# Token blocks on GpSimd's queue, key transposes by DMA and a fifth projection bank in a gated linear recurrence layer

## The edit

Token blocks after the first are loaded by GpSimd, in the same queue as the weights, at fixed jobs (`load_at`). SyncE issues, for each job, a transposing DMA from the keys to `kts`, which has three buffers; TensorE's transposes and VectorE's copies go. A block's transposes come one job later (`xT_at`), its squares stay in their job, or begin earlier for the last. The value projection alternates between two banks, the context's transposes take two or three jobs, and half of the backward weights go to another buffer. In the second stage the freed bank joins the projection's ring, and `gate_bc` is loaded there.

```diff
-        xT_at = {p: 2 + 4 * (p - 1) if p < 8 else 28 for p in range(1, NPREP)}
...
-            sq_at[p] = [xT_at[p] - 3 + i // 2 for i in range(prep_tiles[p])]
-        sq_at[7] = [xT_at[7] - 3] * 2
-        sq_at[8] = [25, 25, 27, 27]
+        xT_at = {p: 3 + 4 * (p - 1) if p < 8 else 29 for p in range(1, NPREP)}
+        xT_per = {p: 2 if p < 7 else 4 if p == 7 else 3 for p in range(1, NPREP)}
+        sq_at = {p: [xT_at[p] - 4 + i // 2 for i in range(prep_tiles[p])] for p in range(1, NPREP)}
+        sq_at[1] = [0, 0, 0, 0]
         rstd_at = {p: max(sq_at[p]) for p in sq_at}
+
+        load_at = {3: 1, 4: 6, 5: 10, 6: 14, 7: 18, 8: 22}
...
             load_ss(0)
             load_ss(1)
             load_ss(2)
-            load_xt(0)
             load_ss(3)
+            load_xt(e, 0)
+            load_ss(4)
+            load_xt(e, 1)
+            load_ss(5)
...
+            for n in range(NJ):
+                N = jobs[n][3]
+                e.wait_ge(S["v_kh"], n + 1)
+                if n >= 3:
+                    e.wait_ge(S["p_P"], n - 2)
+                e.dma_start(out=kts[n % 3][:, 0:N // 128, :], in_=khat[n % 3][:, 0:N], transpose=True).then_inc(S[f"d_kP{n % 3}"], 16)
...
         def job_outer(e, n):
             h, d, hT, N, k, own = jobs[n]
-            e.wait_ge(S["v_kt"], n + 1)
+            e.wait_ge(S[f"d_kP{n % 3}"], 16 * (n // 3 + 1))
...
-                if n >= 2:
-                    job_keysT(e, n - 2)
...
-            for i in range(2):
-                squares(1, i)
...
-                if n >= 3:
-                    keys_copy(n - 3)
...
-            e.wait_ge(S["p_ada"], KD - 4)
+            def load_block(p):
+                for i in range(prep_tiles[p]):
+                    load_xt(e, tile0[p] + i)
+            e.wait_ge(S["p_ada"], KD - 2)
             load_pa(0)
             scale(0)
+            e.wait_ge(S["p_ada"], KD - 1)
+            load_pa(1)
+            load_block(1)
             e.wait_ge(S["p_ada"], KD)
-            load_pa(1)
             load_pa(2)
+            load_block(2)
...
                 if n + 3 < NH:
                     load_pa(n + 3)
...
+                for p in load_at:
+                    if load_at[p] == n:
+                        load_block(p)
...
         def take_bank(e, kind, i):
             r = ring_at[(kind, i)]
-            if r >= 4:
-                was, idx = ring[r - 4]
+            if r == 4:
+                e.wait_ge(S["v_S"], 1)
+            if r >= 5:
+                was, idx = ring[r - 5]
                 e.wait_ge(S[freed_by[was]], idx + 1)
-            return PRJ[r % 4]
+            return PRJ[r % 5]
```

More of the change, by code:

```diff
@@ L56, in build @@
     with ExitStack() as es:
-        names = """d_lbl d_misc d_fw d_c d_ss0 d_ss1 d_ss2 d_ss3 d_ga d_gb d_ktF d_ktG d_x0 d_x1 d_x2 d_x3 d_x4 d_x5 d_x6 d_x7 d_x8 d_x9 d_x10 d_x11 d_sa0 d_sa1 d_sa2 d_sa3
-            d_pa0 d_pa1 d_pa2 d_pa3 d_pa4 d_pa5 d_pa6 d_pa7 d_zb
+        names = """d_lbl d_misc d_misc2 d_fw d_c d_ss0 d_ss1 d_ss2 d_ss3 d_ga d_gb d_ktF d_ktG d_kP0 d_kP1 d_kP2 d_x0 d_x1 d_x2 d_x3 d_x4 d_x5 d_x6 d_x7 d_x8 d_x9 d_x10 d_x11 d_y0 d_y1 d_y2 d_y3 d_sa0 d_sa1 d_sa2 d_sa3
+            d_pa0 d_pa1 d_pa2 d_pa3 d_pa4 d_pa5 d_pa6 d_pa7 d_zb0 d_zb1
             d_wh0 d_wh1 d_wc0 d_wc1 d_wo0 d_wo1 d_wo2 d_wo3 d_xr0 d_xr1 d_xr2 d_out0 d_out1 d_out2
             g_const g_ones v_lb a_lb a_c v_c p_ada v_row p_mT v_mod a_sqx a_ln a_rstd g_xs p_xT a_ev v_ev
-            p_z a_sg p_v v_v a_f v_E g_cy v_kh p_kT v_kt p_P v_S v_rep p_ga v_gate
+            p_z a_sg p_v v_v a_f v_E g_cy v_kh p_P v_S v_rep p_ga v_gate
             p_gt p_g p_z0 p_z1 p_q p_h p_v2 p_cg p_one p_bg p_PF p_PG p_AT p_o p_out
@@ L96, in build @@
         junk = sb(stP, "junk", [128, D], BF16)
-        khat = [sb(stP, f"khat{i}", [128, 512], BF16) for i in range(3)]
+        khat = [sb(stP, f"khat{i}", [128, 512], BF16) for i in range(2)]
         kts = [sb(stP, f"kts{i}", [128, 4, 128], BF16) for i in range(2)]
-        vt2 = sb(stP, "vt2", [128, 4, 128], BF16)
+        gb16 = gate_bc[:].bitcast(BF16)
+        vt2 = gb16[:, 0:512].rearrange("p (a b) -> p a b", b=128)
+        khat.append(gb16[:, 512:1024])
+        kts.append(gb16[:, 1024:1536].rearrange("p (a b) -> p a b", b=128))
         carry = sb(stP, "carry", [128, NH])
@@ L105, in build @@
         ones512 = W[:, 3076:3332].bitcast(BF16)
-        vt = [W[:, 3332 + 256 * i:3588 + 256 * i].bitcast(BF16).rearrange("p (a b) -> p a b", b=128) for i in range(2)] + [vt2[:]]
-        wzb = W[:, 4 * D:8 * D].bitcast(BF16).rearrange("p (h j c) -> p h j c", h=NH, j=KD)
+        vt = [W[:, 3332 + 256 * i:3588 + 256 * i].bitcast(BF16).rearrange("p (a b) -> p a b", b=128) for i in range(2)] + [vt2]
+        wzb_sb = [W[:, 6 * D:8 * D].bitcast(BF16), hTp[0][:].rearrange("p j t -> p (j t)")]
+        wzb = [w.rearrange("p (h j c) -> p h j c", h=4, j=KD) for w in wzb_sb]
         preps = [("pre", 3), ("pre", 2), ("own", 3), ("pre", 1), ("own", 2), ("pre", 0), ("own", 1), ("ctx", 0), ("own", 0)]
@@ L118, in build @@
         set_of = {0: [0, 1, 2, 3], 1: [4, 5, 6, 7], 2: [8, 9, 10, 11], 3: [0, 1, 2, 3], 4: [4, 5, 6, 7], 5: [8, 9, 10, 11],
-                  6: [0, 1, 2, 3], 7: [4, 5], 8: [6, 7, 0, 1]}
+                  6: [0, 1, 2, 3], 7: [4, 5], 8: [6, 7, 8, 9]}
         home = [set_of[p][i] for p in range(NPREP) for i in range(prep_tiles[p])]
         PREP_W = 5
-        nth_at = [home[:xi + 1].count(home[xi]) for xi in range(NT)]
+        nth_at = [1 if xi < 4 else home[4:xi + 1].count(home[xi]) for xi in range(NT)]
         last_at = [max([prep_of[y] for y in range(xi) if home[y] == home[xi]], default=-1) for xi in range(NT)]
-        xT_at = {p: 2 + 4 * (p - 1) if p < 8 else 28 for p in range(1, NPREP)}
-        sq_at = {}
-        for p in range(1, NPREP):
-            sq_at[p] = [xT_at[p] - 3 + i // 2 for i in range(prep_tiles[p])]
-        sq_at[7] = [xT_at[7] - 3] * 2
-        sq_at[8] = [25, 25, 27, 27]
+        xT_at = {p: 3 + 4 * (p - 1) if p < 8 else 29 for p in range(1, NPREP)}
+        xT_per = {p: 2 if p < 7 else 4 if p == 7 else 3 for p in range(1, NPREP)}
+        sq_at = {p: [xT_at[p] - 4 + i // 2 for i in range(prep_tiles[p])] for p in range(1, NPREP)}
+        sq_at[1] = [0, 0, 0, 0]
         rstd_at = {p: max(sq_at[p]) for p in sq_at}
+        load_at = {3: 1, 4: 6, 5: 10, 6: 14, 7: 18, 8: 22}
         ssq = sb(stP, "ssq", [128, NT]); rstd = sb(stP, "rstd", [128, NT])
@@ L158, in xT_groups @@
             for p in range(1, NPREP):
-                per = 4 if preps[p][0] == "ctx" else 2
-                out += [(p, j) for j in range(KD) if xT_at[p] + j // per == n]
+                out += [(p, j) for j in range(KD) if xT_at[p] + j // xT_per[p] == n]
             return out
@@ L185, in build, with load_xt @@
         mrow = W[0:2, 0:2 * D]
+        def load_xt(e, xi):
+            p = prep_of[xi]
+            kind, b = preps[p]
+            xd = {"pre": x_pre, "own": x_own, "ctx": x_ctx}[kind]
+            row = (4 * b + xi - tile0[p]) * 128
+            if last_at[xi] >= 0:
+                e.wait_ge(S["p_xT"], KD * (last_at[xi] + 1))
+            elif home[xi] >= NXT:
+                e.wait_ge(S["p_ada"], KD)
+            e.dma_start(out=homes[home[xi]], in_=xd[row:row + 128, :]).then_inc(S[f"d_y{xi}" if xi < 4 else f"d_x{home[xi]}"], 16)
         def stageP_sp(e):
@@ L197, in load_ss @@
                     e.dma_start(out=wss[c % 4], in_=wss_d[c, :, :]).then_inc(S[f"d_ss{c % 4}"], 16)
[L199 to L208, removed]
             load_ss(0)
@@ L211, in stageP_sp @@
             load_ss(2)
-            load_xt(0)
             load_ss(3)
+            load_xt(e, 0)
+            load_ss(4)
+            load_xt(e, 1)
+            load_ss(5)
             e.dma_start(out=lbl[:].rearrange("p a b c -> p (a b c)"), in_=lbl_d[:, :]).then_inc(S["d_lbl"], 16)
-            e.dma_start(out=onw[:], in_=onw_d[:, :]).then_inc(S["d_misc"], 16)
-            e.dma_start(out=convw[:].rearrange("p a b -> p (a b)"), in_=convw_d[:, :]).then_inc(S["d_misc"], 16)
             e.dma_start(out=normw[:], in_=normw_d[:, :]).then_inc(S["d_misc"], 16)
             e.dma_start(out=badafm[:], in_=badafm_d[:, :]).then_inc(S["d_misc"], 16)
[L219 to L236, removed]
+            load_xt(e, 2)
+            load_ss(6)
+            load_xt(e, 3)
+            load_ss(7)
+            e.dma_start(out=onw[:], in_=onw_d[:, :]).then_inc(S["d_misc2"], 16)
+            e.dma_start(out=convw[:].rearrange("p a b -> p (a b)"), in_=convw_d[:, :]).then_inc(S["d_misc2"], 16)
+            for n in range(NJ):
[4 more added lines that the diff above has]
+                e.dma_start(out=kts[n % 3][:, 0:N // 128, :], in_=khat[n % 3][:, 0:N], transpose=True).then_inc(S[f"d_kP{n % 3}"], 16)
         def job_outer(e, n):
             h, d, hT, N, k, own = jobs[n]
-            e.wait_ge(S["v_kt"], n + 1)
+            e.wait_ge(S[f"d_kP{n % 3}"], 16 * (n // 3 + 1))
             e.wait_ge(S["v_v"], vidx(n) + 1)
```

(56 more changed lines are left out.)

## The program it belongs to

```python
h = rmsnorm(x, norm_w) * (1 + scale) + shift
p = h @ w_in
# recurrence, by head:  f = lb + (1 - lb) * sigmoid(z),  k = 1 - f
# S_t = diag(f_t) S_{t-1} + k_t v_t^T,   o_t = S_t^T q_t     (both directions)
y = concat(rmsnorm(o) * onorm * silu(g), bg * conv3(cg * h_cv) * silu(gate)) @ w_out
out = rmsnorm(x + gate * y, final_norm_w)
```

## The kernel as it stood

| What | Value |
|---|---|
| median of 3 runs | 1003.8 us (1002.1 to 1005.19) |
| profiled execution | 1001.74 us, span of the slowest core 1000.7 us |
| PE busy over the span | 932.1 us (93%) |
| PE busy, 100 to 200 us | 22.67 to 22.69 of each 25 us |
| PE busy, 350 to 950 us | 589.65 of 600 us |
| DMA share, 0 to 75 us | 0.86, 0.92, 1.02 |
| DMA share, 200 to 225 us | 0.95 |
| scaling of two consecutive blocks begins | 133.71 and 157.22 us, four jobs apart |

### Its profile

How to read it: one execution, slowest core, us unless ns; L and a number is a source line. 1 busy time by engine, 2 the same in 40 slices (tenths; PEclk the granted TensorE clock), 3 DMA queues, 4 the chain that set the end, 5 groups by cost and what they waited for, 6 DMA issues and landing times.

```text
span 1000.7 us, 22191 instructions; the slowest of 8 cores (995.4 to 1000.7 us)
## 1 busy us (share of the span) xinstructions
PE 932.1 (93%) x6880; PEld 541.1 (54%) x6880; DVE 671.6 (67%) x1188; ACT 555.9 (56%) x920; POOL 400.1 (40%) x549
## 2 busy tenths in 40 slices
PE   6779999979989999999999999999999999799996
PEld 1157777757745545555555555555555555344442
DVE  0046766656865668888888888888888888534533
ACT  1266766673455546666766666666666666312222
POOL 0223222320013236455464555546455464434342
PEclk9889999998999999999999999999999999899999
DMA  8997265390050015216025134043043035624442
GB/s 259 288 238 164 86 134 132 54 169 2 2 173 7 7 22 79 39 22 111 13 36 92 18 61 68 17 65 59 18 70 54 17 65 90 142 85 142 144 148 105
DMA packets 63122, 87.47 MB, mean 87 GB/s; under 512 B 37536, under 2 KB 37536, under 8 KB 62112
## 3 DMA queue, kind: packets, MB, share of 16 engines
q1 hardware_dynamic: 48208, 56.69, 19.6%
q0 software_dynamic: 14800, 29.36, 18.4%
HBM read 98.62 MB, written 8.39 MB: 107 GB/s over the span
## 4 chain that ended last, share of the span: by engine, by line
PE 84%; POOL 4%; ACT 3%; DMA 3%; issue 2%; DVE 2%; SPq 1%; ACTq 0%; DVEq 0%; POOLq 0%
PE pb L639 44%; PE pb L780 11%; PE pb L748 6%; PE pb L321 5%; PE pb L303 4%; PE pb L254 2%; POOL s_xt L479 2%; PE pb L264 2%; DMA s_W<-w_ss 2%; PE pb L668 1%; PE pb L632 1%; DMA s_wpa<-w_pa 1%; ACT s_junk L337 1%; PE pb L657 1%; POOL s_W L479 1%
## 5 line engine op out<-in xcount | busy, mean ns | idle before, releaser
L639 PE MATMUL pb<-s_hT_own,s_wc 128*128 128x512 bf16 x1024 | 238.8, 381 | 1.8 <-DVE s_gate_bc L988 1.8
L639 PE MATMUL pb<-s_hT_own,s_wh 128*128 128x512 bf16 x1024 | 235.8, 379 | 0.0
L639 PEld LDWEIGHTS pb<-s_hT_own,s_wc 128*128 128x128 bf16 x1024 | 98.0, 98 | 109.8 <-issue 6.4
L639 PEld LDWEIGHTS pb<-s_hT_own,s_wh 128*128 128x128 bf16 x1024 | 97.7, 98 | 106.7
L1183 POOL TENSOR_SCALAR s_acc<-s_u,s_convw 128x512 f32<-128x512 f32 x32 | 22.9, 716 | 183.3 <-PE pb L692 170.3
L780 PE MATMUL pb<-s_hT_own,s_ymixT 128*128 128x512 bf16 x384 | 89.5, 382 | 2.0 <-POOL s_ymixT L1140 0.9
L321 PE MATMUL pb<-s_wpa,s_hTp 128*128 128x128 bf16 x1024 | 69.6, 232 | 0.0
L303 PE MATMUL pb<-s_hTp,s_wpa 128*128 128x512 bf16 x256 | 62.3, 387 | 7.2 <-DMA s_wpa<-w_pa 7.1
L1115 POOL TENSOR_SCALAR s_SpF<-s_UF,s_rF 128x128 bf16<-128x128 f32 x120 | 44.7, 373 | 58.4 <-DVE s_UF L926 55.9
L321 PEld LDWEIGHTS pb<-s_wpa,s_hTp 128*128 128x128 bf16 x1024 | 67.1, 105 | 1.2 <-issue 0.6
L748 PEld LDWEIGHTS pb<-s_wh,s_hT_own 128*128 128x128 bf16 x1024 | 60.9, 99 | 11.4 <-issue 4.1
(11 more groups left out here) (159 smaller groups left out, 1871.3 us busy)
## 6 DMA issues: line engine op xcount, KB each, us to landing
s_wh<-w_hd POOLq DMA_DIRECT2D x8, 1280.0 KB, 12.2
s_wc<-w_cv POOLq DMA_DIRECT2D x8, 1024.0 KB, 10.2
s_W<-w_ss SPq DMA_DIRECT2D x7, 1024.0 KB, 16.6
s_xt<-x_pre SPq DMA_DIRECT2D x12, 512.0 KB, 17.3
s_xt<-x_own SPq DMA_DIRECT2D x12, 512.0 KB, 7.8
s_wc<-x_own SPq DMA_DIRECT2D x11, 512.0 KB, 3.7
out<-s_wc SPq DMA_DIRECT2D x11, 512.0 KB, 2.6
s_wpa<-w_pa POOLq DMA_DIRECT2D x8, 512.0 KB, 11.6
```

The source lines that it names most:

```text
L639: mm = e.matmul(bank[:, :], lhsT=w[:, j, :], rhs=hT_own[:, b, j, :], start=(j == 0), stop=(j == KD - 1))
```

## A guess before measuring

The prediction took TensorE as the first stage's bound, with short waits caused by others, and unchanged matmuls as the second's. Its sum was 1003.8 - 15 - 12 - 3 = 974 us, range 960 to 992 us.

## On the chip

New time over old: 1.0103, so slower.

The change makes the kernel slower: undisturbed runs took 1010.03, 1014.2 and 1015.33 us against a median of 1002.39 us for the kernel before, a ratio of 1.0103 (95% interval 1.0071 to 1.0135). The profiled execution took 1015.33 us, with a span of 1014.2 us on the slowest core.

The account below looks back on a forecast made before the run.

Parts of the forecast that it names:

- that should cover it: First stage: transposes by DMA land in 2.4 us, outer products come some 11 us after the keys, so little waiting remains.
- the strongest way to a slower kernel: First stage: loads delay DMA transposes, each of 32 long jobs loses about 1.5 us, giving 1050 us; chance of slower 0.09.
- The transposes one job later: First stage: moving token transposes one job later removes 15 us of 17.3 us of TensorE's waits for GpSimd's scaling.
- The key transposes off TensorE: First stage: 160 key transposes, 16 us, leave TensorE; 12 us counted as gain because some overlap with neighbours.
- Weights and the fifth bank: Projection-weight waits (7.1 us) and change of stage (3.6 us): 3 us gained together through an earlier value projection and ordered queue.
- the other terms: First stage and change of stage: 15 us from later token transposes, 3 us from weights and the fifth bank.

## Looking back

### Why the prediction was wrong

**The main cause.** The prediction was 974 us, faster; the kernel became 1% slower. The keys, transposed by DMA, come late while GpSimd's loads of tokens and weights are under way on the same DMA engines: TensorE waits 32.7 us for them in the first stage of the changed kernel, 26.2 us of it before the short context jobs. With the key transposes put back on TensorE (and one bank for the values again), these waits vanish, the first stage ends 20.6 us earlier, and the kernel takes 0.991 of the time before (0.9881 to 0.9938). With the DMA transposes kept and the loads beside them cut to a few columns, the transposes land in a median of 2.4 to 2.5 us, the waits fall to 6.2 us, all of it in the context jobs, and the stage ends 24.4 us earlier. The two runs together show it: the 26.2 us need both, the DMA transposes and the loads beside them, and go when either goes.

The Trainium skill's page "DMA: Bandwidth & Descriptors", section "Issuing engines are not separate DMA queues", says that DMAs started by SyncE, ScalarE and GpSimd run on the same 16 DMA engines and interleave. The trace agrees: one transpose took 14.59 us while GpSimd's loads were under way (DMA share 1.05), and the median was 2.4 to 2.5 us with those loads cut.

**The step that failed: "that should cover it".** The prediction put the waits for transposed keys at next to nothing: it set a landing of 2.4 us, taken from the second stage where the queues are quiet, against a lead of some 11 us. Both sizes were wrong at the places that count. In the loaded stretches transposes took 9.10 to 15.13 us on the chain that ended last. And the lead was 6.75 to 7.0 us at the three long waits (at one, issued at 134.57 us, TensorE idle from 141.57 us), because sigmoid, scan and keys use up part of the three jobs between projection and outer product. Only for the context jobs did it come out as said, 6.5 us of short waits. The page before already showed a DMA share of 0.86 to 1.02 in the first 75 us and 0.95 at 200 to 225 us, and token loads of 17.3 us to landing. The prediction gave this mechanism as the strongest way to a slower kernel, at 1050 us and a loss in each of the 32 long jobs; the way was right, its size too large, since TensorE waited only five times before the context jobs, about 24 us of the 26.2 us in three of them.

**The cost of a wait was left out.** After the three long waits the granted TensorE clock was 0.58, 0.67 and 0.53 over the next 4.5 to 5.4 us, much of it at the lower of its two levels of 1.2 and 2.4 GHz. One job behind a wait took 0.58, 1.71 and 2.76 us for outer product, token transposes and values, against 0.22, 0.88 and 1.80 us otherwise: 2.2 us on top of the idle time.

**The transposes one job later: right, and even undersized.** The prediction counted 15 us of 17.3 us of waits for GpSimd's scaling. 0.8 us are left with the change. Those waits also had a tail, in the matmuls behind them: four jobs took 23.5 us before (133.71 to 157.22 us), and without waits, with the transposes on TensorE and the rest of the change, one job takes 4.84 us (94.65 to 99.49 us), 19.4 us for four. So a block lost 4.1 us where its wait is listed with 2.3 us.

**The key transposes off TensorE: right in kind.** The prediction counted 12 us. A job without waits takes 4.61 us with the DMA transposes and 4.84 us with TensorE's: 0.23 us for each of the 32 long jobs, 7 us, and about half of that for each of the 16 short ones, 9 us in all as an estimate. TensorE's busy time before the second stage fell by 12.1 us between the kernels (232.7 to 220.6 us), but stretches at the lower clock lengthen it in both.

**Weights and the fifth bank: wrong.** The prediction counted a gain of 3 us. Waits for projection weights grew from 7.1 to 11.8 us, and they stayed so (12.6 us) with the key transposes on TensorE. In the changed kernel GpSimd issues the first weight load at 33.14 us in place of 26.13 us, and eight token loads stand between the next ones (44.75 to 49.7 us); that this order costs the time is likely, but no run shows it alone. The 3.6 us wait at the change of stage became 1.9 us, but a new wait of 4.9 us for the second stage's own transposed keys followed it, while the gate weights, and `gate_bc` ahead of them, were loading; all behind the first stage took 3.7 us longer. With the transposes back on TensorE this wait was 6.0 us, so it isn't part of the main cause. A term that the prediction didn't have is the wait for ScalarE's evictions of the context tokens: 3.2 us before, 5.9 us after, 7.0 us with the transposes back on TensorE.

In sum, before the second stage TensorE's busy time fell by 12.1 us, but its idle time grew by 21.9 us (45.1 to 67.1 us) where the prediction had it fall by 18 us. The DMA transposes are not the whole miss: with the key transposes back on TensorE the first stage ends 10.7 us earlier than before (267.11 us against 277.84 us), less than the 18 us that the other terms promised, and the part behind it takes 4.4 us longer.

**What stays open.** How a DMA engine divides its time between the two queues isn't settled. With the loads cut into shorter pieces 28.9 us of waits stayed (ratio 1.0188), with the loads dealt out over the jobs 24.5 us (ratio 1.0061); in the first the pieces raised the DMA share themselves (1.50 in place of 0.77), in the second the parts still came in clumps. The Trainium skill's page "DMA: Bandwidth & Descriptors", section "Queues, rings and completion order", says that an engine goes round its queues and takes a whole packet, made of several descriptors, from one before it turns to the next. No run here shows in which order an engine took the packets of the two queues, so this is neither borne out nor refuted.

### What to carry to other kernels

Take the latency of a transfer from the stretch in which it will run, with the loads that will be under way beside it, and compare it with the lead measured from the last producer to the moment the consumer is ready, not with a count of jobs. Work moved off a full TensorE onto the DMA engines can lose where loads keep those busy: here the rest of the change with the transposes on TensorE gave 0.991, with the DMA transposes 1.0103. A wait of TensorE costs more than its idle time when the clock falls behind it.

### What was not expected of the hardware

- The transposes of the long jobs took a median of 2.4 to 2.6 us with the loads beside them cut (100 to 215 us), and up to 15.13 us under loads from another queue, some of them issued after the transpose. Handing over the same loads in smaller parts over more jobs took only a quarter of the waits away (32.7 to 24.5 us).
- Cutting the loads into shorter pieces raised the summed time of the packets for the same bytes: a DMA share of 1.50 for 162 GB/s, against 0.77 for 166 GB/s.
- Behind waits of 7.8 to 8.6 us the granted clock was 0.53 to 0.67 over the next 4.5 to 5.4 us; behind a wait of 1.6 us (127.56 us) the next job's token transposes and value matmuls took 0.88 and 1.80 us, as without a wait.
